# Seams between the branches of a two-layer encoder kernel: order of the high parts, table loads, folded rotations and the last head transposes

**Trace summary.** How to read it: one execution, slowest core, us unless ns; L and a number is a source line. 1 busy time by engine, 2 the same in 40 slices (tenths; PEclk the granted TensorE clock), 3 DMA queues, 4 the chain that set the end, 5 groups by cost and what they waited for, 6 DMA issues and landing times.

```text
span 2315.6 us, 29684 instructions
## 1 busy us (share of the span) xinstructions
PE 2021.9 (87%) x10904; PEld 1275.8 (55%) x10904; DVE 837.1 (36%) x1762; ACT 694.0 (30%) x1316; POOL 41.2 (2%) x47
## 2 busy tenths in 40 slices
PE   7999889999599898988769988999895989889992
PEld 5976866778543333333368776678792433333330
DVE  3556564436532000000074756553645300000002
ACT  3256466342301111111123654654430111111111
POOL 0000000000100000000010000000001000000001
PEclk9999999999789999999979998999997999999996
DMA  7285311213559999999832121122255899999994
GB/s 219 80 282 172 109 37 37 81 66 117 234 212 423 427 427 428 429 429 428 364 110 73 55 73 37 37 73 74 77 214 216 338 429 428 427 429 429 429 425 160
DMA packets 98900, 551.93 MB, mean 238 GB/s; under 512 B 21920, under 2 KB 24352, under 8 KB 73888
## 3 DMA queue, kind: packets, MB, share of 16 engines
q1 hardware_dynamic: 80752, 491.13, 52.2%
q0 software_dynamic: 5232, 38.28, 4.7%
q10 hardware_dynamic: 12800, 20.98, 2.5%
HBM read 518.90 MB, written 52.43 MB: 247 GB/s over the span
## 4 chain that ended last, share of the span: by engine, by line
PE 71%; DMA 13%; DVE 7%; issue 4%; ACT 3%; POOL 1%; DVEq 0%; ACTq 0%; SPq 0%; POOLq 0%
PE bank L944 19%; DMA ring<-in_w_exp_up 11%; PE bank L684 9%; PE bank L685 9%; PE bank L686 9%; PE bank L958 8%; PE bank L758 3%; PE bank L793 3%; ACT wH L1086 1%; PE bank L945 1%; PE bank L807 1%; PE bank L952 1%; PE bank L695 1%; PE bank L803 1%; PE bank L959 1%
## 5 line engine op out<-in xcount | busy, mean ns | idle before, releaser
L945 PE MATMUL bank<-ring,xw 128*64 128x512 f32 x1280 | 578.4, 608 | 0.0
L944 PE MATMUL bank<-ring,xw 128*64 128x512 f32 x1024 | 465.4, 611 | 58.4 <-DMA ring<-in_w_exp_up 39.5
L1773 DVE TENSOR_TENSOR hid<-sg,bank 64x512 f32<-64x512 f32 x80 | 55.2, 692 | 818.6 <-ACT sg L1279 818.5
L944 PEld LDWEIGHTS bank<-ring,xw 128*64 128x64 f32 x1024 | 141.9, 141 | 345.7 <-issue 345.7
L958 PE MATMUL bank<-ring,hidT 128*64 128x512 f32 x640 | 291.2, 602 | 38.0 <-issue 37.6
L959 PE MATMUL bank<-ring,hidT 128*64 128x512 f32 x640 | 293.0, 605 | 0.0
L684 PE MATMUL bank<-wH,hH 128*128 128x256 f32 x832 | 240.5, 289 | 10.3 <-DVE hL L1400 4.2
L686 PE MATMUL bank<-wH,hL 128*128 128x256 f32 x832 | 237.8, 286 | 0.0
L685 PE MATMUL bank<-wL,hH 128*128 128x256 f32 x832 | 236.6, 284 | 0.0
L1279 ACT ACTIVATE sg<-bank 64x512 f32<-64x512 f32 x80 | 47.1, 588 | 573.2 <-PE bank L945 573.2
L684 PE MATMUL bank<-hH,wH 128*128 128x512 f32 x448 | 188.4, 421 | 3.6 <-ACT av L1053 2.6
(11 more groups left out here) (248 smaller groups left out, 2725.3 us busy)
## 6 DMA issues: line engine op xcount, KB each, us to landing
ring<-in_w_exp_up SPq DMA_DIRECT2D x64, 2048.0 KB, 18.7
ring<-in_w_exp_down SPq DMA_DIRECT2D x64, 2048.0 KB, 16.8
ring<-in_w_exp_gate SPq DMA_DIRECT2D x48, 2048.0 KB, 18.7
ring<-in_w_in SPq DMA_DIRECT2D x22, 2048.0 KB, 7.8
spare<-in_w_exp_gate SPq DMA_DIRECT2D x16, 2048.0 KB, 24.2
ybuf<-ysb ACTq DMA_DIRECT2D x160, 128.0 KB, 9.6
ring<-in_w_out SPq DMA_DIRECT2D x4, 2048.0 KB, 8.0
blocks<-xbuf SPq DMA_DIRECT2D x16, 512.0 KB, 6.8
```

Of the source, the lines that this page charges most:

```text
L944: first = pe.matmul(bank[q][0:WIN, :], xw[q][:, k, :], g[:, k, :], start=(k == 0), stop=(k == KT - 1))
L945: last = pe.matmul(bank[q][WIN:P, :], xw[q][:, k, :], u[:, k, :], start=(k == 0), stop=(k == KT - 1))
```

**Starting point.**

| | before |
|---|---|
| time, median of 3 | 2315.16 us (2315.04 to 2316.68) |
| the profiled execution's own time | 2317.4 us, span 2315.6 us |
| TensorE busy | 2021.9 us (87%) |
| VectorE, ScalarE busy | 837.1 us (36%), 694.0 us (30%) |
| mean granted clock of TensorE | 0.946 |
| dense part of layer 0, about | 46 to 600 us of the span |
| dense part of layer 1, about | 1240 to 1850 us |
| waits for rotated heads (L1433) directly before B, layer 0 | 2.92 and 1.30 us |
| behind B, layer 0: last output (L1131) ends, last gate matmul (L686) ends | 398.33, 402.34 us |

**Task.**

```python
h = rms_norm(x, norm1_g[l]);  proj = h @ w_in[l]
aq, ak, av, bq, bk, bv, cq, gl = jnp.split(proj, split_idx, axis=-1)
# A: differential attention, 4 heads, rotary, RMS sub-norm of each head
oa = diff_attention(apply_rope(aq), apply_rope(ak), av, lam)
oa = rms_norm(oa, subln_g[l]) * (1.0 - lam_init)
# B: 8 query heads, 2 key heads, q and k normalised, then axial rotary
bq = apply_rope(rms_norm(bq, q_norm_g[l]), ang_2d)
bk = apply_rope(rms_norm(bk, k_norm_g[l]), ang_2d)
ob = gqa_attention(bq, bk, bv)
# C: cross-attention, 4 heads, into 256 memory tokens
oc = memory_attention(cq, mk, mv)
ya, yb, yc = oa @ w_up_a[l], ob @ w_up_b[l], oc @ w_up_c[l]
g = sigmoid(gl)
x = x + (g[0] * ya + g[1] * yb + g[2] * yc) @ w_out[l]
h2 = rms_norm(x, norm2_g[l])      # then 32 experts, 2 for each token
experts, weights = hier_route(h2, ...)
x = x + moe_forward(h2, experts, weights, w_gate[l], w_up[l], w_down[l])
# after both layers: rms_norm(x, final_norm_g)
```

**Change tried.** At the seams between the branches it changes the order of work. ScalarE makes the high parts of a branch's output directly behind its last output, ahead of the last gate and the last weight chunk; in A they are read straight from PSUM, with no copy to `oT`. A one-element activation (`load_table`) loads the next function table at seven places. The products of gains and cosines or sines for B (`foldc`, `folds`) are made with six VectorE instructions ahead of A's gates, where 24 stood behind them. Weight chunks between the rotated heads are split in halves. The last two head transposes of B go into B's first item, behind its gate units, which are now 8 in that item; the maxima of that item are taken between the last rotations. Four buffers move to other offsets.

```diff
+    if br == 1:
+        return KT + (GATE_UNITS - LATE_UNITS - KT) * (q - 1) // (n - 1) if q else 0
     return (GATE_UNITS - LATE_UNITS) * q // n
...
-    roped = at("roped", [P, 2, CW], 64)
-    raw = at("raw", [P, 4, CW], 66)
+    roped = at("roped", [P, 2, CW], 38)
+    raw = at("raw", [P, 4, CW], 72)
     tmp = at("tmp", [P, 512], 70)
     pT = at("pT", [P, 2, 4, P], 72)
     junk = at("junk", [P, D], 72)
-    foldc = at("foldc", [P, 2, TT, 2, 32], 72)
-    folds = at("folds", [P, 2, TT, 2, 32], 74)
+    foldc = at("foldc", [P, 2, TT, 2, 32], 34)
+    folds = at("folds", [P, 2, TT, 2, 32], 36)
...
+                if q == 0 and last_heads:
+                    head_transposes()
                 if n < items[-1]:
                     scores(br, n + 1)
+                if q == 0 and last_heads:
+                    head_transposes()
+                    pe.wait_ge(tr_out, cnt_["tr"])
                 turn(n)
...
-            for _ in range(2):
-                head_transposes()
-            pe.wait_ge(tr_out, cnt_["tr"])
-            attention(l, 1)
+            attention(l, 1, last_heads=2)
...
+        def load_table(func):
+            act.activation(warm, eps[:], func)
...
                 exps(n)
+                if q == 0:
+                    last_heads()
                 for f in gates_at(br, q):
...
+            if br == 0:
+                load_table(ACT.Sqrt)
             outputs(items[-1])
             if br == 0:
                 act.activation(hsq[:], hsq[:], ACT.Sqrt, scale=1.0 / P, bias=eps[:, 0:1]).then_inc(sq_root, 1)
                 own(sq_root)
+                for h in range(4):
+                    act.wait_ge(sub_turned, 4 * l + h + 1)
+                    act.activation(oH[h][:], bank[4 + h][:], ACT.Copy, scale=subg[:, l:l + 1]).then_inc(o_high, 1)
+                    own(o_high)
+            else:
+                for k in range(4):
+                    act.activation(oH[k][:], oT[:, k, :], ACT.Copy).then_inc(o_high, 1)
+                    own(o_high)
             gate_out(KT - 1)
             high_chunks(l, [up[1]])
-        def high_heads():
-            for k in range(4):
-                act.activation(oH[k][:], oT[:, k, :], ACT.Copy).then_inc(o_high, 1)
-                own(o_high)
         def sigmoids():
...
                 squares(("n1", l), TT, lambda t: xres[:, t, :], lambda t: act.wait_ge(combined, (l - 1) * TT + t + 1))
+                load_table(ACT.Exp)
...
-            for h in range(4):
-                act.wait_ge(sub_turned, 4 * l + h + 1)
-                act.activation(oT[:, h, :], bank[4 + h][:], ACT.Copy, scale=subg[:, l:l + 1]).then_inc(sub_out, 1)
-                own(sub_out)
-                act.activation(oH[h][:], oT[:, h, :], ACT.Copy).then_inc(o_high, 1)
-                own(o_high)
             sigmoids()
+            load_table(ACT.Sqrt)
...
-                if i == TT:
-                    high_chunks(l, chunks_of("bq")[1:])
-                if i == 2 * TT:
-                    high_chunks(l, chunks_of("gate1")[:1])
-            for i in range(2):
-                turned_head(3 * TT - 2 + i)
-            attention(l, 1)
-            high_heads()
+                if i in (TT, TT + 1):
+                    high_half(l, chunks_of("bq")[1], i - TT)
+                if i in (2 * TT, 2 * TT + 1):
+                    high_half(l, chunks_of("gate1")[0], i - 2 * TT)
+            load_table(ACT.Exp)
+            def last_heads():
+                for i in range(2):
+                    turned_head(3 * TT - 2 + i)
+            attention(l, 1, last_heads)
             sigmoids()
+            load_table(ACT.Exp)
             high_chunks(l, chunks_of("cq"))
             for h in range(4):
                 dense_out(av[:, h, :], 512)
                 if h == 2:
                     high_chunks(l, chunks_of("gate2")[:1])
             attention(l, 2)
-            high_heads()
             sigmoids()
+            load_table(ACT.Sqrt)
             high_chunks(l, chunks_of("out0") + chunks_of("out1"))
...
             act.sem_inc(y_all, 1)
+            load_table(ACT.Sqrt)
...
-                maxima(n)
+                if br != 1 or q:
+                    maxima(br, n)
...
                 dve.wait_ge(o_high, 12 * l + 4 * br + k + 1)
-                dve.tensor_tensor(oL[:, k, :], oT[:, k, :], oH[k][:].bitcast(F32), ALU.subtract).then_inc(o_split, 1)
+                if br == 0:
+                    dve.scalar_tensor_tensor(out=oL[:, k, :], in0=bank[4 + k][:], scalar=subg[:, l:l + 1], in1=oH[k][:].bitcast(F32),
+                                             op0=ALU.mult, op1=ALU.subtract).then_inc(o_split, 1)
+                else:
+                    dve.tensor_tensor(oL[:, k, :], oT[:, k, :], oH[k][:].bitcast(F32), ALU.subtract).then_inc(o_split, 1)
...
             low_chunk(l, chunks_of("up0")[1])
+            for m in range(2):
+                g2 = qg[:, l, m].rearrange("p (a c) -> p a c", a=2)
+                dve.tensor_tensor(foldc[:, m], g2.unsqueeze(1).broadcast_to([P, TT, 2, 32]),
+                                  cosB[:].unsqueeze(2).broadcast_to([P, TT, 2, 32]), ALU.mult)
+                dve.tensor_tensor(folds[:, m, :, 0], g2[:, 1].unsqueeze(1).broadcast_to([P, TT, 32]), sinB[:, :, 0], ALU.mult)
+                folded = dve.tensor_tensor(folds[:, m, :, 1], g2[:, 0].unsqueeze(1).broadcast_to([P, TT, 32]), sinB[:, :, 1], ALU.mult)
+            v(folded)
             gates(l, 0)
-            for m in range(2):
-                for t in range(TT):
-                    g2 = qg[:, l, m].rearrange("p (a c) -> p a c", a=2)
-                    dve.tensor_tensor(foldc[:, m, t], g2, cosB[:, t].unsqueeze(1).broadcast_to([P, 2, 32]), ALU.mult)
-                    dve.tensor_tensor(folds[:, m, t, 0], g2[:, 1], sinB[:, t, 0], ALU.mult)
-                    last = dve.tensor_tensor(folds[:, m, t, 1], g2[:, 0], sinB[:, t, 1], ALU.mult)
-            v(last)
...
+                if i == 3 * TT - 2:
+                    maxima(1, l * NI + BRANCH_ITEMS[1][0])
...
-                if i == TT:
-                    low_chunk(l, chunks_of("bq")[1])
-                if i == 2 * TT:
-                    low_chunk(l, chunks_of("gate1")[0])
+                if i in (TT, TT + 1):
+                    low_half(l, chunks_of("bq")[1], i - TT)
+                if i in (2 * TT, 2 * TT + 1):
+                    low_half(l, chunks_of("gate1")[0], i - 2 * TT)
```

More of the change, by code:

```diff
@@ L247, in _build @@
     lam = sb("lam", [P, DEPTH])
+    warm = lamd[:, 0:1]
     eps = sb("eps", [P, 1])
@@ L390, in _build @@
     sq_root = sem("sq_root")
-    sub_out = sem("sub_out")
     o_high = sem("o_high")
@@ L766, in first_scores, with attention @@
             scores(br, l * NI + BRANCH_ITEMS[br][0])
-        def attention(l, br):
+        def attention(l, br, last_heads=0):
             items = [l * NI + n for n in BRANCH_ITEMS[br]]
@@ L1094, in high_half, with attention @@
             own(act_high)
-        def attention(l, br):
+        def attention(l, br, last_heads=lambda: None):
             maps_t = 1 if br == 0 else 2
@@ L1474, in lambdas, with maxima @@
                 v(dve.tensor_tensor(subg[:, l:l + 1], subg[:, l:l + 1], laminit[:, l, 1:2], ALU.mult))
+        def maxima(br, n):
+            cols = 512 if br < 2 else MEM
+            scale = HD ** -0.5 if br < 2 else P ** -0.5
+            for m in range(2):
+                q = 2 * (n % 2) + m
+                dve.wait_ge(s_done, 2 * n + m + 1)
+                wait(dve, exp_done, 2 * n + m - 3)
+                v(dve.tensor_reduce(mx[:, q:q + 1], bank[m][:, 0:cols], AX.X, ALU.max))
+                dve.tensor_scalar(nbias[:, q:q + 1], mx[:, q:q + 1], -scale, None, ALU.mult).then_inc(bias_ready, 1)
+                own(bias_ready)
         def attention(l, br):
             cols = 512 if br < 2 else MEM
-            scale = HD ** -0.5 if br < 2 else P ** -0.5
             items = [l * NI + n for n in BRANCH_ITEMS[br]]
-            def maxima(n):
-                for m in range(2):
[L1483 to L1488, removed]
             def normalise(n):
@@ L1593, in _ @@
             low_chunk(l, chunks_of("up0")[1])
-            gates(l, 0)
-            for m in range(2):
-                for t in range(TT):
-                    g2 = qg[:, l, m].rearrange("p (a c) -> p a c", a=2)
-                    dve.tensor_tensor(foldc[:, m, t], g2, cosB[:, t].unsqueeze(1).broadcast_to([P, 2, 32]), ALU.mult)
-                    dve.tensor_tensor(folds[:, m, t, 0], g2[:, 1], sinB[:, t, 0], ALU.mult)
-                    last = dve.tensor_tensor(folds[:, m, t, 1], g2[:, 0], sinB[:, t, 1], ALU.mult)
-            v(last)
+            for m in range(2):
+                g2 = qg[:, l, m].rearrange("p (a c) -> p a c", a=2)
[4 more added lines that the diff above has]
+            v(folded)
+            gates(l, 0)
             def head_sums(i):
```

**Effect.** The kernel now needs 2.3% less time.

| | before | after |
|---|---|---|
| time, median | 2315.92 us (2315.04 to 2317.93, 4 runs) | 2260.91 us (2258.11 to 2270.62, 4 runs) |
| ratio to before | 1 | 0.977, 95% interval 0.9754 to 0.9787 |
| profiled execution: time, span | 2317.4, 2315.6 us | 2262.93, 2261.1 us |
| TensorE busy | 2021.9 us | 2008.1 us |
| granted clock, dense stretch of layer 0 | 0.97 (153 to 585 us) | 1.00 (153 to 560 us) |

A forecast was written before the change was run, and what follows sets the result against it. TensorE was taken to set the pace, so its seam waits and the slower clock after them count. Per layer 10 + 3 + 3 + 6.5 - 2 + 2 = 22.5 us, 45 us for both: 2270 us, range 2257 to 2286 us.

The forecast's parts named there:

- the early fold products: Before B's first rotated key head: the 24 small products behind its 3.7 us wait go ahead, saving 3 us a layer.
- the clock: Behind the seam stalls: four stretches at granted clock 0.50 to 0.70 lose 6.5 us a layer, regained without the stalls.
- 10 us of this wait: Before the three up-projections: of 11.5 us waited for low parts, 1.5 us stay and 10 us go.
- The last heads inside B's first item: Directly before branch B: eight gate units cover 4.2 us of waits for rotated heads, saving 3 us net a layer.
- the 1 us taken off for one eviction: In B's first item: covering the 4.2 us wait with gate units costs one eviction, about 1 us.
- Tables loaded early: On a few chains: early table loads take off 1.28 us each, about 2 us a layer.
- The 2 us taken back behind C: At the merge behind C: VectorE sets the pace there, so 2 us a layer are subtracted from the gain.
- The expert stage: Behind the dense part: it streams weights, loads begin when dense slots come free, so it should move forward whole.
- The strongest way to a slower end: Expert stream starts no earlier, giving back all the gain; two transposes in B's first item add some 2 us a layer: 2319 us.

**Why the prediction was right, and where it was off.**

The prediction said 2270 us, in a range of 2257 to 2286 us, faster with a chance of 0.96. Measured were 2260.91 us. Direction and range held; the gain was 53 to 55 us where 45 were forecast. Of its terms the early fold products were wrong, and the clock was sized too low.

**The main cause is that ScalarE makes the high parts of a branch's output directly behind the last output.** With the old order alone put back the kernel took 2285.77 us, 22 of the 53 us. Before, a gate eviction and a 1.91 us weight chunk stood ahead of them, and TensorE waited 11.5 us in layer 0 before the three up-projections. After, 0.5 us. The forecast counted 10 us of this wait; the starts of the three up-projections came closer to the last values by 2.8 + 4.4 + 4.4 = 11.6 us. But new waits for VectorE's gate products stand behind these starts, 2.4 us in A's up-projection and 1.1 us in C's, so the order saves about 7 us of idle time a layer, and 4 to 5 us through the clock. The mechanism was right; the wait was sized too high, for of the waits that would take its place the forecast took off only 2 us, for C. Which of the two, gate or weight chunk, cost more was not tried.

**The clock was the term mis-sized most.** The forecast took 6.5 us a layer from four stretches of 3 to 4 us behind the stalls. But the low clock began ahead of them (the first two rows below), went on behind one (the last row), and one dip was missed (the two rows from 263 to 271 us):

```profile
226.00:229.00 3.00, 1.46 (x4) 0.72 (x5) 1.38 (x2) 2.87 (x5) 0.00 (x0) 0.82 0.02 5
302.00:306.00 4.00, 1.22 (x4) 0.58 (x4) 3.76 (x12) 0.62 (x2) 0.00 (x0) 0.63 0.00 0
...
263.00:267.00 4.00, 2.67 (x17) 2.67 (x18) 3.06 (x14) 1.35 (x5) 0.00 (x0) 0.81 0.00 0
267.00:271.00 4.00, 4.00 (x29) 4.00 (x28) 0.79 (x4) 1.24 (x5) 0.00 (x0) 0.76 0.00 0
410.50:414.50 4.00, 4.00 (x15) 3.19 (x14) 1.79 (x3) 3.59 (x6) 0.00 (x0) 0.78 0.60 179
```

These rows of the kernel before (busy us by engine, TensorE first; the granted clock is the third number from the right) add 0.5, 1.5, 0.8, 1.0 and 0.9 us. Over the whole dense stretch the mean granted clock rose from 0.97 to 1.00 in layer 0 (432 x 0.03, about 13 us) and from 0.96 to 0.99 in layer 1 (460 x 0.04 less 430 x 0.01, about 14 us), each good to some 2 us, as the clock is read to two decimals. Some of these 27 us fell where TensorE stood still, as in the second row, and cost nothing. What the clock was worth is read from TensorE's busy time for the same 2219 matmuls of a layer: it fell from 400.2 to 391.4 us in layer 0 and from 399.9 to 388.9 us in layer 1, together 19.7 us where 13 were forecast. TensorE's idle time fell by 35.1 us, where the other terms made 32. The two add up to the gain of the dense part, 54.8 us.

The granted clock is at one of two levels, 2.4 or 1.2 GHz, and a value between them is a mean of the stretch: behind B's stall in the kernel before the stretch from 406.5 to 410.5 us reads 0.50, and the one from 410.5 to 414.5 us 0.78. The Trainium skill states the same two levels ("TensorE: Matmul & The Clock Gate", section "What's actually happening"), and these rows agree.

**The last heads inside B's first item** were counted with 3 us a layer, clock apart. With them ahead of B again the kernel took 2273.87 us, 12 us more than the changed kernel: in B's items TensorE stood idle 4.4 us longer in each layer, and its matmuls took 2.4 us (layer 0) and 2.8 us (layer 1) longer, which is the clock. Right in mechanism, sized too low: of the 1 us taken off for one eviction hardly anything was a new cost. That wait is 0.54 us after and was 0.53 us before; new is one of 0.30 us.

**The early fold products** were counted with 3 us a layer, and this step failed. Put back alone they cost nothing measurable (2261.91 us). Ahead of A's gates they occupy VectorE for 1.6 us while TensorE waits for the first gate product, 2.4 us instead of 0.8 us; behind the gates, as 24 instructions, they make it wait 2.5 us for the first key head. The forecast saw the wait that goes and not the one that comes. The wait of 3.7 us before was not the folds' alone: a table load stands in the same chain, and without the early loads alone the wait was 0.9 us instead of 0.3 us. With folds, tables and whole chunks all put back it returned, and the way from A's up-projection to B went from 37.4 to the old 44.2 us; that kernel took 2269.4 us. The three are worth 9 to 10 us together. Folds and tables put back without the chunks were not run.

**Tables loaded early** were counted with 4 us for the kernel. Without them it took 2265.37 us, 4.5 us more than 2260.91 us, within the uncertainty right. **The 2 us taken back behind C** were right for layer 0: its up-projection starts 4.4 us closer to C and still takes 23.9 us. TensorE's busy time in it fell by 1.2 us, and as much new wait came, 1.1 us of it for one of VectorE's gate products, so the clock regained there is worth nothing. In layer 1 it was worth 1.2 us (25.1 before, 23.9 us after).

**The expert stage** moved forward whole, as forecast: its first matmul came 28.6 us earlier in layer 0 and 55.5 us earlier in layer 1, and from the first to the last of its gate and up matmuls it took 496.9 and 494.8 us before, 496.6 and 497.1 us after. The strongest way to a slower end, that its weight stream keeps its start, did not happen.

The three parts put back on their own (22, 12 and 9 to 10 us) make 43 to 44 of 53 us. The dense stretches of the traces leave 1.5 us of layer 0 and 7.1 us of layer 1 over, and nearly all of both lies in A's up-projection. One part is a wait counted twice. The 2.4 us for A's first gate product go when the high parts are late again, and fall to 0.8 us when the folds stand behind the gates again, so both runs give back the same wait and look cheaper than they are; that is 1.7 us in layer 0 and 2.4 us in layer 1. The other part, 5 us in layer 1, is the clock. TensorE was busy in that up-projection for 26.1 us before and 24.7 us in the changed kernel, but for 24.2, 23.1 and 23.1 us in the runs with the high parts, the last heads and the group of three put back. Why the clock fell there in some of these kernels and not in others stays open. The new offsets of four buffers were kept in every run, so their worth was not measured.

**What to carry to other kernels.**

At a seam, look at what the helper engine does between the last value that the next stage needs and that stage's first operand; anything there that is needed later (a gate, a weight chunk) goes behind it. Count a stall of TensorE with the low clock that goes with it, and follow the clock from where it leaves 1.00 until it reads 1.00 again. When work is moved off one chain, find the wait that it will cause where it now stands, and take back chained causes together before judging them: one alone may hide in the slack that the others left.

**What the hardware showed that was not expected.**

- The same stall does not always cost the same clock. The wait before A's up-projection stood in both layers of the kernel before (9.2 us from last values to its start, twice), but the up-projection took 24.2 us in one and 26.4 us in the other. In the changed kernel a wait of 2.4 us in the middle of it left the clock at 1.00 in layer 0; in layer 1, with 2.41 us, the clock fell to 0.61 in the stretch behind it. The up-projection took 25.0 and 26.6 us.

```profile
1326.00:1330.00 4.00, 1.71 (x5) 1.42 (x6) 2.88 (x9) 3.81 (x7) 0.00 (x0) 0.86 0.68 223
1330.00:1333.00 3.00, 3.00 (x10) 2.29 (x9) 0.01 (x1) 1.70 (x3) 0.00 (x0) 0.61 1.04 396
```

- A switch of ScalarE's table cost 1.28 us here and no more: behind B in the changed kernel the chunk before it ends at 388.67 us, the load starts at 388.68 us, and the sigmoid starts at 389.98 us. The Trainium skill ("ScalarE: Activation LUTs", section "What ACT_TABLE_LOAD costs") has the same load, about 1283 ns, and adds a drain of about 1380 ns to every switch. This trace has no room for a drain, and the measurement decides.
